# Moving the memory key/value tiles into the mixer of the even layers, and reordering the ends of the out-projections

**Profile.** How to read it: one execution, slowest core, us unless ns; L and a number is a source line. 1 busy time by engine, 2 the same in 40 slices (tenths; PEclk the granted TensorE clock), 3 DMA queues, 4 the chain that set the end, 5 groups by cost and what they waited for, 6 DMA issues and landing times.

```text
span 2912.3 us, 50244 instructions; the slowest of 8 cores (2906.7 to 2912.3 us)
## 1 busy us (share of the span) xinstructions
PE 2750.3 (94%) x18415; PEld 1577.2 (54%) x18544; DVE 1496.4 (51%) x2570; ACT 952.7 (33%) x2026; POOL 182.1 (6%) x348
## 2 busy tenths in 40 slices
PE   2899899999999999999999999999999999999997
PEld 0455755555555555545545576545555555554553
DVE  1764533556544445464667553354655443545556
ACT  2430322464222022235533132135532211223463
POOL 0000000011000000001000000001000000000110
PEclk9999999999999999999999999999999999999999
DMA  8033155276332421246632315448533431214475
GB/s 203 10 52 63 28 100 91 39 129 121 62 57 51 73 37 30 37 79 110 115 72 33 67 23 92 77 66 133 100 64 63 76 59 31 50 30 75 74 125 152
DMA packets 75803, 214.80 MB, mean 74 GB/s; under 512 B 10064, under 2 KB 24016, under 8 KB 75376
## 3 DMA queue, kind: packets, MB, share of 16 engines
q0 software_dynamic: 48384, 173.04, 36.2%
q1 hardware_dynamic: 27184, 38.55, 4.8%
HBM read 367.05 MB, written 19.62 MB: 133 GB/s over the span
## 4 chain that ended last, share of the span: by engine, by line
PE 91%; DVE 4%; ACT 2%; issue 2%; DMA 1%; DVEq 0%; SPq 0%; ACTq 0%
PE PSA L296 75%; PE PSA L430 3%; PE PSA L311 2%; PE PSA L527 2%; PE PSA L549 2%; DMA XP<-xt 1%; PE PSA L372 1%; PE PSA L538 1%; DVE TT L999 1%; PE PSA L381 1%; PE PSA L561 1%; ACT H L682 1%; PE PSA L575 1%; DVE H L918 1%; PE PSA L454 0%
## 5 line engine op out<-in xcount | busy, mean ns | idle before, releaser
L296 PE MATMUL PSA<-H,WB 128*128 128x416 bf16 (+2 forms) x8660 | 1584.7, 344 | 14.4 <-ACT TT L813 4.4
L296 PEld LDWEIGHTS PSA<-H,WB 128*128 128x128 bf16 x8704 | 850.9, 98 | 710.9 <-issue 25.4
L296 PE MATMUL PSA<-YA,WB 128*128 128x512 bf16 (+2 forms) x3264 | 679.2, 364 | 23.6 <-DVE YA L1031 5.9
L296 PEld LDWEIGHTS PSA<-YA,WB 128*128 128x128 bf16 x3328 | 319.3, 98 | 341.1 <-issue 26.2
L682 ACT ACTIVATE H<-XP 128x512 bf16<-128x512 f32 (+1 forms) x296 | 179.0, 617 | 338.4 <-DVE XP L925 338.4
L925 DVE TENSOR_TENSOR XP<-PSA,XP 128x512 f32<-128x512 f32 x256 | 176.2, 690 | 192.7 <-PE PSA L296 191.4
L1122 DVE TENSOR_TENSOR TT<-PSA,TT 128x416 f32<-128x416 f32 (+1 forms) x160 | 93.8, 588 | 317.1 <-PE PSA L296 315.2
L1246 POOL DMA_DIRECT2D WB<-wst x208 | 111.0, 536 | 2105.2 <-PE PSA L296 1891.5
L918 DVE SCALAR_TENSOR_TENSOR H<-XP,GV,RS 128x512 bf16<-128x512 f32 x256 | 178.2, 749 | 98.1 <-ACT RS L677 98.1
L826 ACT ACTIVATE YA<-PSA 128x416 bf16<-128x416 f32 (+1 forms) x160 | 82.1, 514 | 273.0 <-PE PSA L296 272.9
L813 ACT ACTIVATE TT<-PSA 128x416 f32<-128x416 f32 (+1 forms) x160 | 81.9, 514 | 266.8 <-PE PSA L296 254.2
(11 more groups left out here) (125 smaller groups left out, 1905.2 us busy)
## 6 DMA issues: line engine op xcount, KB each, us to landing
WB<-wst POOLq DMA_DIRECT2D x200, 512.0 KB, 6.1
TT<-ckt POOLq DMA_DIRECT2D x64, 512.0 KB, 11.6
TT<-cv POOLq DMA_DIRECT2D x64, 512.0 KB, 12.3
XP<-xt SPq DMA_DIRECT2D x4, 2048.0 KB, 41.0
yt<-XP SPq DMA_DIRECT2D x4, 2048.0 KB, 8.6
TT<-memt SPq DMA_DIRECT2D x16, 128.0 KB, 8.0
nmk<-TT SPq DMA_DIRECT2D x16, 128.0 KB, 9.5
nmv<-TT SPq DMA_DIRECT2D x16, 128.0 KB, 11.3
```

Source lines behind the costliest of these rows:

```text
L296: ins = pe.matmul(PSA[:, b, 0:m], lhsT=wv[:, kc, col0:col0 + 128], rhs=src[:, kc, t0:t0 + m], start=(kc == 0), stop=(kc == nk - 1))
```

**Starting point.**

| what | value |
| --- | --- |
| median of 3 runs | 2912.07 us (2910.8 to 2912.25) |
| the profiled execution | 2913.84 us, span of its slowest core 2912.3 us |
| TensorE busy | 2750.3 us, 94% of the span |
| VectorE, ScalarE busy | 51%, 33% of the span |
| chain that ended last | TensorE 91%, VectorE 4%, ScalarE 2%, issue 2%, DMA 1% |
| longest single wait of TensorE | 45.3 us, at the start, for the first norm |
| waits at the start of the four out-projections in blocks | 3.6 us (even layers) and 3.9 us (odd layers) in total |
| stores of memory keys and values, issue to landing | 9.5 and 11.3 us (medians) |

**Reference program.**

```python
def pool_sgu_mixer(h, pool_buf, pos0, w_in, pool_maps, pool_scale, sgu_w, sgu_b, sgu_g, w_out):
    z = h @ w_in
    xa, ga, u, v, gb = ...                       # five parts of 1024 columns
    ext = jnp.concatenate([pool_buf, xa], axis=1)
    pooled = causal_multi_pool(ext, L, pos0)     # trailing means, windows 2, 4, 8, 16 by group
    ya = grouped_maps(pooled) * pool_scale * silu(ga)
    vn = rms_norm(v, sgu_g)
    yb = u * chunk_spatial_mix(vn, sgu_w, sgu_b) * silu(gb)
    return concatenate([ya, yb]) @ w_out, ext[:, -POOL_CTX:], vn

def memory_kv(mem, g, w_k, w_v):
    mn = rms_norm(mem, g)
    return mn @ w_k, mn @ w_v                    # 256 memory tokens

for i in range(4):
    # even i: pool_sgu_mixer; odd i: a gated short convolution, also with an out-projection
    xp, xs = xp + mixer(rms_norm(xp)), xs + mixer(rms_norm(xs))
    kp, vp = memory_kv(mem_prompt, norm_mem_g[i], w_k[i], w_v[i])
    xp = xp + cross_attend(rms_norm(xp), kp, vp, w_q[i], w_o[i])
    xs = xs + cross_attend(rms_norm(xs), cache_mem_k[i], cache_mem_v[i], w_q[i], w_o[i])
```

**Modification.** In the even layers the four rounds of memory keys/values leave the gate and u projections: round 0 goes ahead of the last grouped map, round 1 behind it, round 2 behind the first v tile, round 3 ahead of the last mix. The weight order, the evictions, copies and stores follow them, and the tiles that they use lie in other parts of TT. The norm of the memory is split in two halves in the pooled stage. GpSimd issues the first six cache loads four weight pieces after the last memory weights. The out-projections begin with the six row tiles that are ready first and wait for the other two behind them; the sample matmuls of the last block follow each group; and the transposes and products of the last two attention units come one group later. Core of the diff:

```diff
+            kv = lambda q: (cols("w_k", i, 0, q * 256), cols("w_v", i, 0, q * 256))
             for g in (3, 2, 1, 0):
                 yield cols("w_in_ab", j, 0, g * 256)
                 if g < 3:
                     yield "pool_maps", 4 * j + g + 1, 0, 2, 0, 256
                 yield cols("w_in_ab", j, 0, D + g * 256)
+            yield from kv(0)
             yield "pool_maps", 4 * j, 0, 2, 0, 256
+            yield from kv(1)
             for q in range(4):
                 yield cols("w_out_ab", j, 0, q * 256)
             for q in range(4):
                 yield cols("w_in_ab", j, 0, 3 * D + q * 256)
+            yield from kv(2)
+            yield from kv(3)
...
-            flat = TB[:, 0, 0:2048] if i % 2 else TT[:, 0, :].bitcast(BF16)[:, 0:2048]
+            flat = TB[:, 0, 0:2048] if i % 2 else TT[:, 2, :].bitcast(BF16)[:, 0:2048]
             return flat.rearrange("p (k m) -> p k m", k=8)
 
         def mslot(i, n):
 
-            row = TB[:, 1, :].bitcast(F32) if i % 2 else T1
+            row = TB[:, 1, :].bitcast(F32) if i % 2 else T2[:, 1024:2048]
...
-            def proj(w, col0, nk, src, t, name, blks=range(5), fresh=None, table=BLK):
+            def proj(w, col0, nk, src, t, name, blks=range(5), fresh=None, table=BLK, order=None,
+                     gate=None):
+
 
                 n, wv = w
                 for bi in blks:
                     t0, m = table[bi]
                     b = acc(t, *name, bi)
                     GRP[name, bi] = b
-                    for kc in range(nk):
+                    rows = order if order and bi == blks[0] else list(range(nk))
+                    for kc in rows:
+                        if gate and bi == blks[0] and kc == rows[6]:
+                            pe.wait_ge(*gate)
                         if fresh is not None:
                             for hb in range(t0 // 512, (t0 + m - 1) // 512 + 1):
                                 pe.wait_ge(*DV.at("h", fresh, hb, kc))
                         ins = pe.matmul(PSA[:, b, 0:m], lhsT=wv[:, kc, col0:col0 + 128], rhs=src[:, kc, t0:t0 + m],
-                                        start=(kc == 0), stop=(kc == nk - 1))
+                                        start=(kc == rows[0]), stop=(kc == rows[-1]))
                     ins.then_inc(*MM.inc(*name, bi))
...
-            def out_proj(wd, r0, name):
+            def out_proj(wd, r0, name, order, early):
+
                 for pr in range(4):
                     w = wcols(wd, r0, 8, pr * 256, 256)
                     for jj in range(2):
-                        if pr == 0 and jj == 0:
-                            pe.wait_ge(*DV.at("y", *name))
-                        proj(w, jj * 128, 8, YA, DV, ("x", *name, pr * 2 + jj), table=MBLK)
-
-            def out_group(name, nn, bi, fc, w, bs):
+                        first = pr == 0 and jj == 0
+                        if first:
+                            pe.wait_ge(*DV.at(*early))
+                        proj(w, jj * 128, 8, YA, DV, ("x", *name, pr * 2 + jj), table=MBLK,
+                             order=order if first else None, gate=DV.at("y", *name) if first else None)
+
+            def out_group(name, nn, bi, fc, w, bs, early=None):
 
 
                 wn, wv = w
+                if early:
+                    pe.wait_ge(*DV.at(*early))
+                proj(w, (fc % 2) * 128, 8, YA, DV, ("x", *name, fc), [bi], gate=DV.at("y", *name) if early else None)
                 if bi == 3:
+                    ring["kept"] = bs if fc < 7 else None
+                    if fc % 2 == 0 and fc:
+                        WUSE[ring["wn"]] = ("x", *name, fc, 3)
+                    ring["wn"] = wn
+                    if fc == 0 and name[1] == 2:
+                        pe.wait_ge(*DV.at("os", name[0]))
                     for kc in range(8):
                         ins = pe.matmul(PSA[:, bs, fc * 16:(fc + 1) * 16],
                                         lhsT=wv[:, kc, (fc % 2) * 128:(fc % 2) * 128 + 128],
                                         rhs=YA[:, kc, 2048:2064], start=(kc == 0), stop=(kc == 7))
-                    ring["kept"] = bs
                     if fc == 7:
                         ins.then_inc(*MM.inc("xs", *name))
-                proj(w, (fc % 2) * 128, 8, YA, DV, ("x", *name, fc), [bi])
-                if fc == 7:
-                    ring["kept"] = None
+                        WUSE[wn] = ("xs", *name)
                 if fc == 1 and bi:
                     sums(nn, bi - 1)
...
-            def out_blocks(wd, r0, name, nn):
+            def out_blocks(wd, r0, name, nn, early):
                 w = []
                 bs = None
-                pe.wait_ge(*DV.at("y", *name))
                 for bi in range(4):
                     if bi == 3:
                         bs = acc(DV, "xs", *name)
                         GRP["xs", *name] = bs
+                        ring["kept"] = bs
                     for fc in range(8):
                         if bi == 0 and fc % 2 == 0:
                             w.append(wcols(wd, r0, 8, fc * 128, 256))
-                        out_group(name, nn, bi, fc, w[fc // 2], bs)
+                        out_group(name, nn, bi, fc, w[fc // 2], bs, early if bi == 0 and fc == 0 else None)
...
+                if i % 2 == 0 and q >= 2:
+                    ring["b"] = 0 if q == 2 else 6
...
+                memory_kv(i, 0)
                 grouped(0)
-                out_proj(("w_out_ab", j), 0, (i, 0))
+                memory_kv(i, 1)
+                out_proj(("w_out_ab", j), 0, (i, 0), [2, 3, 4, 5, 6, 7, 0, 1], ("ya", j, 3, 4))
...
                 v_tile(0)
+                memory_kv(i, 2)
                 for ti in range(1, 17):
                     v_tile(ti)
                     mix_tile(ti - 1)
+                memory_kv(i, 3)
                 mix_tile(16)
                 for pr in range(4):
-                    memory_kv(i, pr)
...
-                out_blocks(("w_out_ab", j), D, (i, 1), 2 * i + 1)
+                out_blocks(("w_out_ab", j), D, (i, 1), 2 * i + 1, ("yb", j, 5, 4))
...
-                        out_proj(("w_out_c", j), 0, (i, 0))
-                out_blocks(("w_out_c", j), D, (i, 1), 2 * i + 1)
+                        out_proj(("w_out_c", j), 0, (i, 0), list(range(8)), ("odd", j, 5))
+                out_blocks(("w_out_c", j), D, (i, 1), 2 * i + 1, ("odd", j, 13))
...
-                    if fc == 1:
+                    if fc == 2:
                         turn(15)
                         mixed(14)
-                    if fc == 3:
+                    if fc == 4:
                         mixed(15)
-                pe.wait_ge(*DV.at("os", i))
                 bs = acc(DV, "xs", i, 2)
                 GRP["xs", i, 2] = bs
+                ring["kept"] = bs
+                pe.wait_ge(*DV.at("o", i, 15, 1))
                 for fc in range(8):
                     out_group((i, 2), nxt, 3, fc, wo[fc // 2], bs)
...
+                        if k == 7:
+                            memory_kv(i, 0)
+                            memory_kv(i, 1)
...
+                    if ti in (0, 16):
+                        memory_kv(i, 2 if ti == 0 else 3)
                 for pr in range(4):
-                    memory_kv(i, pr)
...
+                    if g == 0:
+                        memory_norm(i, 4, 8)
                     pooled(2 * g + 1)
+                    if g == 0:
+                        memory_kv(i, 0)
                     grouped(g)
+                    if g == 1:
+                        memory_norm(i, 0, 4)
                 DV.now["y", i, 0] = DV.count
+                memory_kv(i, 1)
                 residual((i, 0))
 
                 def v_norm(ti):
@@ -1082,14 +1116,13 @@
                     ins.then_inc(*DV.inc("mixs", j, 7))
 
                 v_norm(0)
+                memory_kv(i, 2)
                 for ti in range(1, 17):
                     v_norm(ti)
                     v_mix(ti - 1)
-                    if ti == 2:
-                        memory_norm(i)
+                memory_kv(i, 3)
                 v_mix(16)
                 for pr in range(4):
-                    memory_kv(i, pr)
...
+                            pool.wait_ge(*DV.at("mixs", i // 2, 7))
                             pool.wait_ge(*STO.at("nsv", i // 2))
-                        elif k == 2 and i % 2 == 0:
                             for m in range(4):
                                 pool.wait_ge(*STK[m].at(i, 12 + m))
...
-                weights((40 if i % 2 == 0 else 48) - 6)
-                weights(2)
-                cache(i, 0, 6)
-                weights(2)
+                if i % 2 == 0:
+                    weights(32 - 6)
+                    cache(i, 0, 6)
+                    weights(8 + 4)
+                else:
+                    weights(48 - 6)
+                    weights(2)
...
+                    sp.wait_ge(*DV.at("pooled", j, 3))
+                    memory_load(i)
...
+                    memory_store(i, 0, 12)
```

(29 more changed lines are left out.)

**Forecast.** TensorE, busy for 94% of the span, sets the end, so only its gaps and low-clock stretches can be won. The terms 10 + 6 + 7 + 3 + 5 = 31 us, counted as 28, gave 2884 us (2870 to 2900 in 8 of 10 cases).

**Outcome.** Run time stayed within half a per cent, down by 0.42%.

The changed kernel takes 2901.19 us in the median of five executions, against 2912.25 us before; the ratio is 0.9958, with a 95% interval of 0.9942 to 0.9974. It is faster by 0.4%, where 1% was forecast. By the other four executions the changed kernel takes 2900.6 us (2898.48 to 2901.91). The profiled execution took 2899.92 us.

The account below looks back on a forecast made before the run.

Parts of the forecast that it names:

- the first two terms: In the even layers: 10 us net from the v stages, and 5.9 us from the out-projection behind the pooled half.
- all the rest: Outside those stages: last unit's transpose later, 6.9 us; samples' wait behind a group, 3.5; six early rows, 5 in all.
- The out-projection behind the pooled half no longer waits, 5.9 us: Pooled stage of the even layers: the first out-projection's wait for the last mix goes, a gain of 5.9 us.
- the way in which the time could end on the other side: Pooled stage: VectorE's residual adds behind round 1's copies, late stores, long weight waits; 20 us lost per even layer, 2922 us.
- So the v stage nets 10 us: V stages of the even layers: memory rounds fill TensorE's gaps; less the new weight waits, 10 us gained.
- The wait ahead of round 3: End of the v stage: round 3's weights take slots freed after the last v tile; TensorE idles some 6 us.
- a gap paid twice in the clock: Behind the last mix the granted clock falls to 0.62 over 9 us, so idle time there costs again.
- The other new wait, for round 2's second piece: V stage: these weights land 6.1 us after their slot's last use, against about 5 us of work; 1.5 us, 3 in all.
- The transpose of the last unit comes a group later, 6.9 us: Attention stages: moving the last unit's transpose one group later removes a wait, a gain of 6.9 us.
- The samples' wait goes behind a group, 3.5 us: Sample matmuls of the last block: their wait is put behind a group of work, a gain of 3.5 us.
- the six row tiles that each blocked out-projection begins with, 5 us in all: Four blocked out-projections: starting with six early rows hides about 1.2 us of each, 5 us in all.

**Why the prediction was wrong.**

The forecast was 2884 us (2870 to 2900), and the measured time 2901.2 us. The direction was right; of 28 us of gain 11 came, and the time lies just outside the range.

The main cause: two memory rounds set close together in the pooled stage of the even layers (from a layer's first projection to its first v tile) free their weight slots and fill their staging slots faster than DMA serves them there, and the slowest core loses more in that stage than the change wins in the v stage (from the first v tile to the first gate projection). With the memory rounds left where they were and only the out-projections and last units changed, the kernel takes 2893.4 us; with the rounds moved as well, 2900.6 (median of four). With round 1 alone taken out of that place, into the middle of the first out-projection, it takes 2889.8 us (mean of two), and the cores' spans, 24 us apart in the profiled execution of the changed kernel and 17 to 19 in the other three, are within 8.4 and 11.2 us. The first layer's pooled stage, with its two rounds taken off at 3.5 us each, then takes 217.3 to 219.3 us on the eight cores, against 217.2 to 218.9 with no round in it; in the changed kernel the slowest core takes 227.5.

Against the kernel before, on core 0, which is the slowest in both profiles, and with the rounds taken off in the same way: the two pooled stages lost 6.1 and 0.4 us where 5.9 us of gain were forecast, the two v stages won 2.7 and 1.6 us where 10 were forecast, and all the rest won 15.2 us where 15 were forecast. So the whole miss lies in the first two terms, and two thirds of it in the pooled stage. That the rest agrees is luck: 6.9 us of its forecast didn't come, and the other parts brought more.

Compared with the kernel that has the out-projections and last units changed alone (means of its cores 0 to 3), the changed kernel's slowest core takes 11 us more up to the first v tile of the first layer (284.8 against 273.8, of which 1.6 us stand ahead of the first projection, in the first loads) and 3.4 us more for the pooled stage of the third (200.8 against 197.4); the two v stages give back 2.4 and 0.2. That is +11.8 us, and its span stands 11.5 us above theirs (2898.4 against a median of 2886.9). The fastest core, 2, has -0.8 and -1.6 in the pooled stages and -6.7 and -2.8 in the v stages: -11.9 us, and its span is 2874.7 us. The program and the mean clock (0.989) are the same; what is seen to differ is when transfers landed: the first out-projection's first weights 12.5 us after their issue on core 0, 10.8 on core 2.

Point by point:

- "The out-projection behind the pooled half no longer waits, 5.9 us": this is the step that failed. It held for the wait on VectorE and not for the stage. On core 0 a wait of 2.94 us for weights and two of 2.41 and 2.65 us for evictions stood in its place in the first layer, with a lowered clock behind them (0.91 over the next 18 us), so the first layer's stage lost 6 us in net where it was to win 3. The mechanism was named, as the way in which the time could end on the other side, late stores with VectorE behind them, but with medians of 9.5 and 11.3 us for landing taken as what would be met. At this place a store took 24.06 us and weights almost 13 us, while 3 MB of weights, 1 MB of gains and biases and the stores were under way at once. Putting the stores ahead of the gain and bias loads gave 8.9 us back and left no wait for weights at that out-projection, but waits for evictions of up to 2.5 us on seven of eight cores; staging slots of its own for round 1 gave 7.1 us and left waits for weights of up to 4.6 us. So neither the stores nor the weights alone are the cause.
- "So the v stage nets 10 us", the gain of filling its gaps less the new weight waits: right on a core whose transfers land in time (7.3 and 4.1 us, core 2), not on the slowest (2.7 and 1.6 us, core 0). The wait ahead of round 3, forecast at 6 us, was 5.3 us at its shortest and 8.4 us at its longest, and on core 0 the weights of the first gate projection came 2.5 us late as well: six pieces were issued within 3.2 us, and the forecast reckoned with one landing time for all. Nor is a gap paid twice in the clock, as the forecast had it: behind 7.0 us of idling sixteen matmuls took 1.6 us longer, and in the kernel before, behind two gaps of 6.1 us in all at this place, thirty-two took 2.4 us longer. The other new wait, for round 2's second piece, was forecast at 1.5 us in each layer, where its own 6.1 us to landing less 5 us of work make 1.1; on core 0 it took 0.7, in one layer alone. With round 2 set ahead of the last mix and round 3 later the kernel takes 2892.9 us, 7.6 us less than the changed one.
- "The transpose of the last unit comes a group later, 6.9 us": this gain in the attention stages didn't come. The 6.9 us were there in the changed kernel to the digit, at the same place in each layer: the wait stands ahead of unit 8's transpose, behind the transposes of the sample scores, and unit 15's transpose hadn't waited before. The profile gave four waits of up to 1.7 us each, which matched four layers, and their place was guessed from that. The changed kernel at this place, in the first layer (start, us, engine, line, operation; in brackets the idle time ahead and its releaser):

```profile
628.87 0.38 PE L644 MATMUL PSA<-ident,SCX 128*64 128x128 f32 x2
630.98 0.61 PE L560 MATMUL PSA<-identb,TB 128*128 128x128 bf16 x8 [1.74 <-DVE TB L1211]
```

- "The samples' wait goes behind a group, 3.5 us", and the six row tiles that each blocked out-projection begins with, 5 us in all: right, and a little more than forecast. With these parts changed alone each attention stage is 1.0 to 1.2 us shorter, 4.2 in all, and the out-projections in blocks start 1.8 to 1.9 us earlier each, 7.4 in all, because the six rows and the wait on the last two overlap the whole gap. With the 2.3 us that the first out-projections saved of their waits, and some 2 to 3 us at the start of the odd layers, this makes most of the 18.6 us that these parts gave alone, against 15 forecast for them, or 8 without the 6.9 that didn't come.

What stays open: with round 1 in the middle of the first out-projection, round 2 ahead of the last mix and round 3 behind the first gate and u projections the kernel takes 2884.8 us, 8.5 us less than with the out-projections and last units alone. That this is near the forecast's 2884 us is no proof of its sum, for the rounds lie elsewhere. Weights still arrive late behind the v stage on some cores (4.8 us on the slowest), and with round 1 out of the gap that it was to fill, the first out-projection waits for VectorE again, 2.0 us in each even layer on every core (2.9 in the kernel before, none in the changed one). Whether fewer pieces at once behind the v stage would bring the rest wasn't tried.

**What to carry to other kernels.**

Work that is small for TensorE but has full-sized loads and stores is no free filler for a gap: here 3.5 us of matmuls used 1 MB of weights, twice within 11 us, and the ring of six slots had to be refilled in a stage that had no reserve. Loads that only a later stage needs (here 1 MB of gains and biases) cost in such a stage too: with them behind the stores instead of ahead the kernel took 8.9 us less. Put such pieces between long ones, and ask of each new order which use frees the slot of the next load. Read a new wait from what is in flight at that moment, not from a median over the kernel, and read the slowest core and the fastest of one execution side by side: where they part at the same clock, transfers are the first suspect. A wait's total and count don't say where it stands; look at the timeline before moving anything.

**What the runs showed of the hardware.**

The cores whose numbers stand together (0 and 1, 2 and 3, 4 and 5, 6 and 7) part by 9.9 to 18.1 us in the profiled execution of the changed kernel (8.2 to 18.5 over its four executions), in either direction, and by 0.6 to 3.5 us in the profiled one of the kernel before. The Trainium skill (HBM Reference, section Specifications (TRN2)) says that the two cores of a memory domain share its bandwidth. The pattern would fit two cores that ask for the same burst at the same moment, one of them served late; no run here shows it by itself.

A short piece behind a gap runs at the lower of the two clock levels: on core 0 the first sixteen matmuls of round 3 took 3.53 us after 7.0 us of idling, at a granted clock of 0.50 (1.2 GHz), where those of round 0 took 1.91 us with no idle time ahead, at 1.00. By the end of these sixteen the clock was back: the next sixteen took 1.91 us.
